# The last tile of a hybrid layer: projection by halves, no state update

## The edit

In the last tile the state update is left out (its result is read by no one): the four `kv` matmuls and VectorE's update. The gate product `aoT` is made in two halves of four feature blocks, each with its own signal. The output projection goes into two banks of `pb` instead of `po`, takes the gMLP half of its inputs first, then transposes the attention half and finishes one column half after the other. Square, norm and add go by column halves; the second half of the add is VectorE's. The store is split into two.

```diff
-        uses += [("sc", t), ..., ("kv0", t), ("kv1", t), ("ag0", t), ("ag1", t)]
+        uses += [("sc", t), ("sp0", t), ("sp1", t), ("bg0", t), ("bg1", t)]
+        uses += [("kv0", t), ("kv1", t)] if more else []
+        uses += [("ag0", t), ("ag1", t)]
-    return uses + [("boT", ntiles - 1)]
+    return uses + [("y0", ntiles - 1), ("y1", ntiles - 1), ("boT", ntiles - 1)]
...
 # SyncE
-        store(ntiles - 1)
+        t = ntiles - 1
+        sy.wait_ge(s_out, t + 1)
+        sy.dma_start(out=out[t * 128:(t + 1) * 128, 0:512], in_=xr[t % NX][:, 0:512]).then_inc(st_out[t % NX], 16)
+        sy.wait_ge(s_yh, 1)
+        sy.dma_start(out=out[t * 128:(t + 1) * 128, 512:1024], in_=xr[t % NX][:, 512:1024]).then_inc(st_out[t % NX], 16)
...
 # TensorE, in attend(t), ahead of the kv matmuls
+            if t + 1 == ntiles:
+                return
...
+        def last_output(t):
+            py = [claim(f"y{hh}", t) for hh in range(2)]
+            for c0 in (0, 4):
+                te.wait_ge(s_al, c0 // 4 + 1)
+                for hh in range(2):
+                    for fc in range(c0, c0 + 4):
+                        te.matmul(py[hh][:, :], lhsT=aoT_[t][:, fc, :], rhs=wo[:, hh, fc, :], start=(fc == 0), stop=False, skip_group_check=True)
+            transposed_bo(t)
+            te.wait_ge(s_boT, t + 1)
+            for hh in range(2):
+                for fc in range(8, 16):
+                    ins = te.matmul(py[hh][:, :], lhsT=boT_[t][:, fc - 8, :], rhs=wo[:, hh, fc, :], start=False, stop=(fc == 15), skip_group_check=True)
+                ins.then_inc(done(f"y{hh}", t), 1)
...
-        transposed_bo(ntiles - 1)
-        output(ntiles - 1)
+        last_output(ntiles - 1)
...
 # ScalarE
-        square_y(ntiles - 1)
+        for hh in range(2):
+            pt = filled(se, f"y{hh}", ntiles - 1)
+            se.activation(out=t2[:, hh * 512:(hh + 1) * 512], in_=pt[:, :], func=AF.Square, accum_out=stat[:, 32 + 3 * hh:33 + 3 * hh]).then_inc(s_ssy, 1)
...
 # VectorE
-            update_state(t)
+            if more:
+                update_state(t)
             normed_o(t)
-        take_boT(ntiles - 1)
-        mean_y(ntiles - 1)
-        normed_y(ntiles - 1)
+
+        t = ntiles - 1
+        take_boT(t)
+        ve.wait_ge(s_ssy, t + 1)
+        ve.tensor_scalar(out=stat[:, 36:37], in0=stat[:, 32:33], scalar1=1.0 / D, scalar2=EPS, op0=ALU.mult, op1=ALU.add).then_inc(s_mh, 1)
+        ve.wait_ge(s_mh, 1)
+        ve.wait_ge(s_ssy, t + 2)
+        ve.tensor_scalar(out=stat[:, 33:34], in0=stat[:, 35:36], scalar1=1.0 / D, scalar2=stat[:, 36:37], op0=ALU.mult, op1=ALU.add).then_inc(s_msy, 1)
+        ve.wait_ge(s_ry, t + 1)
+        for hh in range(2):
+            hc = slice(hh * 512, (hh + 1) * 512)
+            pt = pb[number[f"y{hh}", t] % NB]
+            ve.scalar_tensor_tensor(out=t2[:, hc], in0=pt[:, :], scalar=stat[:, 34:35], in1=pgB[:, hc], op0=ALU.mult, op1=ALU.mult).then_inc(s_yn, 1)
+        ve.wait_ge(s_yn, t + 2)
+        ve.wait_ge(ld_xr[t % NX], 16 * (t // NX + 1))
+        ve.tensor_tensor(out=xr[t % NX][:, 512:1024], in0=xr[t % NX][:, 512:1024], in1=t2[:, 512:1024], op=ALU.add).then_inc(s_yh, 1)
...
 # GpSimd
-            gated_a(t)
-        root_y(ntiles - 1)
-        add_y(ntiles - 1)
+            if t + 1 < ntiles:
+                gated_a(t)
+
+        t = ntiles - 1
+        ge.wait_ge(s_u1, t + 1)
+        for hh in range(2):
+            gs = slice(4 * hh, 4 * hh + 4)
+            ge.wait_ge(s_sgT, 2 * t + hh + 1)
+            ge.tensor_tensor(out=aoT_[t][:, gs, :], in0=uT[:, gs, :], in1=sgT[:, gs, :], op=ALU.mult).then_inc(s_al, 1)
+        root_y(t)
+        ge.wait_ge(s_yn, t + 1)
+        ge.wait_ge(ld_xr[t % NX], 16 * (t // NX + 1))
+        ge.tensor_tensor(out=xr[t % NX][:, 0:512], in0=xr[t % NX][:, 0:512], in1=t2[:, 0:512], op=ALU.add).then_inc(s_out, 1)
```

More of the change, by code:

```diff
@@ L74, in list_of_uses @@
         uses += [("lr", t + 1)] if more else []
-        uses += [("sc", t), ("sp0", t), ("sp1", t), ("bg0", t), ("bg1", t), ("kv0", t), ("kv1", t), ("ag0", t), ("ag1", t)]
+        uses += [("sc", t), ("sp0", t), ("sp1", t), ("bg0", t), ("bg1", t)]
+        uses += [("kv0", t), ("kv1", t)] if more else []
+        uses += [("ag0", t), ("ag1", t)]
         uses += [("gl", t + 1)] if more else []
-    return uses + [("boT", ntiles - 1)]
+    return uses + [("y0", ntiles - 1), ("y1", ntiles - 1), ("boT", ntiles - 1)]
 def build_nc(ntiles=NT):
@@ L209, in build_nc @@
     s_o, s_sso, s_mso, s_ro, s_bo, s_boT = sem("o_psum"), sem("sso"), sem("mso"), sem("ro"), sem("bo"), sem("boT")
+    s_al, s_mh, s_yh = sem("aoT_last_halves"), sem("y_last_mean_half"), sem("y_last_halves")
     s_y, s_ssy, s_msy, s_ry, s_yn, s_out = sem("y_psum"), sem("ssy"), sem("msy"), sem("ry"), sem("yn"), sem("out_tile")
@@ L307, in sp_program @@
                 load_xr(t + 1)
-        store(ntiles - 1)
+        t = ntiles - 1
[3 more added lines that the diff above has]
+        sy.dma_start(out=out[t * 128:(t + 1) * 128, 512:1024], in_=xr[t % NX][:, 512:1024]).then_inc(st_out[t % NX], 16)
         for i in range(NX):
-            sy.wait_ge(st_out[i], 16 * len(range(i, ntiles, NX)))
+            sy.wait_ge(st_out[i], 16 * (len(range(i, ntiles, NX)) + (1 if i == (ntiles - 1) % NX else 0)))
     def pe_program():
```

## The computation

```python
h = rmsnorm(x, pre_g);  z = h @ w_in         # x: (8, 2048, 1024); z is split into
# a_u, a_v, a_gate (1024 each), b_q, b_k (512 each), b_v, b_gate (1024 each), b_lr (16)
a_out = chunked_sgu(gelu(a_u), gelu(a_v), ...) * silu(a_gate)   # gMLP half: u * (W_s LN(v) + b)
o     = gla_chunked(b_q, b_k, b_v, log_sigmoid(b_lr @ w_a2 + b_a2) / 16)
        # 4 heads: within a chunk (q k^T) v; between chunks S_t = diag(a_t) S_{t-1} + k_t v_t^T
b_out = rmsnorm_per_head(o) * silu(b_gate)                      # attention half
y     = concat([a_out, b_out]) @ w_out       # (2048 -> 1024)
out   = x + rmsnorm(y, post_g)
```

## Where the time went without the edit

| what | value |
|---|---|
| time, median of 3 | 584.83 us (584.49 to 663.38) |
| profiled execution, time | 583.93 us |
| profiled execution, span of the slowest core | 582.9 us (cores 577.4 to 582.9) |
| PE busy | 522.0 us, 90% |
| DVE, ACT, POOL busy | 276.6, 281.1, 259.6 us |
| chain that ended last | PE 79%, DMA 7%, DVE 4%, POOL 4% |

### One profiled run, no edit

One profiled execution on the slowest core, in us unless ns is written; L12 is line 12 of the kernel. 1 busy time (PEld: TensorE's weight loads), 2 busy tenths in 40 slices (PEclk: granted clock), 3 DMA queues, 4 the chain that ended last, 5 costly groups with the idle time before them and its releaser, 6 DMA issues.

```text
span 582.9 us, 13413 instructions; the slowest of 8 cores (577.4 to 582.9 us)
## 1 busy us (share of the span) xinstructions
PE 522.0 (90%) x5104; PEld 349.5 (60%) x5104; DVE 276.6 (47%) x568; ACT 281.1 (48%) x511; POOL 259.6 (45%) x269
## 2 busy tenths in 40 slices
PE   1799339899979979999999999999999999999983
PEld 1486116588634744857676766757584857676751
DVE  3347026655224254646455554547364636454350
ACT  4253033466404436464646564654556464645530
POOL 4390333335332545353635444544545353635341
PEclk9999759999979979999999999999999999999988
DMA  7999999594021342215322232322322315212010
GB/s 189 171 171 187 172 205 203 74 157 80 1 73 72 91 119 46 93 40 98 56 67 88 57 100 56 98 58 84 73 82 50 103 33 91 55 45 76 1 46 36
DMA packets 42384, 52.45 MB, mean 90 GB/s; under 512 B 31425, under 2 KB 31553, under 8 KB 42322
## 3 DMA queue, kind: packets, MB, share of 16 engines
q1 hardware_dynamic: 37858, 34.79, 22.8%
q0 software_dynamic: 4464, 16.81, 18.5%
HBM read 52.67 MB, written 8.39 MB: 105 GB/s over the span
## 4 chain that ended last, share of the span: by engine, by line
PE 79%; DMA 7%; DVE 4%; POOL 4%; issue 3%; ACT 1%; SPq 0%; DVEq 0%; POOLq 0%; ACTq 0%
PE pb L339 26%; PE pb L328 25%; PE po L433 20%; DMA xn<-x 4%; DMA wi_v<-w_in 2%; PE pb L382 1%; PE po L399 1%; PE pb L350 1%; PE pb L408 1%; PE po L396 1%; DVE bo L751 1%; DMA wreg<-x 1%; POOL xr L944 1%; ACT t L617 1%; PE pb L357 1%
## 5 line engine op out<-in xcount | busy, mean ns | idle before, releaser
L930 POOL TENSOR_TENSOR usg<-usg,t 128x1024 f32<-128x1024 f32 x16 | 37.7, 2355 | 55.2 <-DVE t L785 55.2
L328 PE MATMUL pb<-wi_bg,hT 128*128 128x512 bf16 x256 | 61.8, 397 | 0.0
L328 PE MATMUL pb<-wi_v,hT 128*128 128x512 bf16 x256 | 60.6, 389 | 1.1 <-DMA wi_v<-w_in 1.1
L339 PE MATMUL pb<-hT,wi_au 128*128 128x128 bf16 x1024 | 59.8, 219 | 0.0
L339 PE MATMUL pb<-hT,wi_ag 128*128 128x128 bf16 x1024 | 59.8, 219 | 0.0
L339 PEld LDWEIGHTS pb<-hT,wi_ag 128*128 128x128 bf16 x1024 | 58.4, 98 | 0.3
L328 PE MATMUL pb<-wi_av,hT 128*128 128x512 bf16 x256 | 57.9, 379 | 0.0
L339 PEld LDWEIGHTS pb<-hT,wi_au 128*128 128x128 bf16 x1024 | 57.8, 98 | 0.0
L433 PE MATMUL po<-wreg,aoT 128*128 128x512 bf16 x208 | 50.6, 387 | 2.0 <-POOL aoT L935 1.5
L907 POOL TENSOR_TENSOR edk<-cs 128x256 f32<-128x256 f32 (+1 forms) x48 | 43.9, 944 | 18.4 <-DVE cs L710 18.4
L944 POOL TENSOR_TENSOR xr<-xr,t 128x1024 f32<-128x1024 f32 x16 | 37.6, 2352 | 27.4 <-DVE t L795 27.4
(11 more groups left out here) (150 smaller groups left out, 893.2 us busy)
## 6 DMA issues: line engine op xcount, KB each, us to landing
xr<-x SPq DMA_DIRECT2D x16, 512.0 KB, 4.0
out<-xr SPq DMA_DIRECT2D x16, 512.0 KB, 2.9
xn<-x SPq DMA_DIRECT2D x12, 512.0 KB, 4.3
wreg<-w_out POOLq DMA_DIRECT2D x2, 2048.0 KB, 24.8
wreg<-x SPq DMA_DIRECT2D x4, 512.0 KB, 7.3
wi_v<-w_in POOLq DMA_DIRECT2D x2, 1024.0 KB, 16.6
wi_bg<-w_in POOLq DMA_DIRECT2D x2, 1024.0 KB, 28.7
wi_av<-w_in POOLq DMA_DIRECT2D x2, 1024.0 KB, 30.6
```

Of the source, the lines that this page charges most:

```text
L328: ins = te.matmul(pt[:, :], lhsT=hT[:, c, :], rhs=wi[what][:, c, :], start=(c == 0), stop=(c == 7))
L339: ins = te.matmul(pt[:, j * 128:(j + 1) * 128], lhsT=wi[what][:, c, j * 128:(j + 1) * 128], rhs=hT[:, c, :], start=(c == 0), stop=(c == 7))
L930: ge.tensor_tensor(out=uT[:, :, :], in0=uT[:, :, :], in1=t1, op=ALU.mult).then_inc(s_u1, 1)
```

## On the chip

The kernel now needs 0.65% less time.

The kernel takes 580.31 us (median of 6 runs, 579.88 to 581.01) where the kernel before, run beside it, takes 584.17 us. (Some executions of a program on eight cores are disturbed on a whole die and take much longer, as two of the six of the kernel before did with 613 and 663 us; medians of the kernel before and ratios here leave them out, and with them its median is 584.66 us.) The ratio of the two is 0.9935, with a 95% interval of 0.992 to 0.9949: 0.65% faster, 3.8 us (3.0 to 4.7), within the 2% either way.

The account below looks back on a forecast made before the run. Only the last 25 us count, where TensorE sets the pace, then one chain. Savings of 2.4 us in the projection and about 2 us in the tail, together 4.4, give about 580.4 us from 584.8; range 578.8 to 582.6.

Parts of the forecast that it names:

- a saving of 4.4 us: Last tile: 2.4 us saved in the projection and about 2 us in the tail, taken off 584.8 us.
- The state update, left out of the last tile, hardly gates anything.: Last tile: removing four state matmuls and VectorE's updates hardly matters; no size given.
- TensorE starts 2.9 us earlier.: Last projection: with the first half product done at about 562.6, TensorE starts some 2.9 us earlier, after under 1 us idle.
- The full clock is a large part of the 2.4 us saved in the projection.: Last projection: ends at 571.6 against 574.05, 2.4 us saved, with sixteen gMLP matmuls at full clock in about 3.45 us.
- The transposes behind all gMLP work leave TensorE idle for about 1.5 us.: Mid-projection, last tile: transposes take 0.5 us, then their 1.22 us eviction leaves TensorE idle about 1.5 us, nothing hiding it.
- The tail saves about 2 us up to the end of the add.: Last matmul to end of add, 6.1 us before: column halves of square, norm and add save about 2 us.
- The 0.4 us for the square: Tail: the square of the first bank runs under the second bank's matmuls, saving 0.4 us.
- the first half of the norm lets GpSimd start 0.6 us earlier: Tail: the first half of the norm releases GpSimd 0.6 us earlier.
- its add is 1.2 us shorter: Tail: the add falls from 2.34 to 1.17 us, with VectorE taking the other half.
- Two smaller stores count as zero.: End of the kernel: two smaller stores instead of one were counted as zero gain.
- The strongest way to the other side, half clock through all 32 matmuls.: Last projection: two new gaps keep TensorE at half clock, adding about 6.9 us, ending at 587 us; no separate chance given.

## Looking back

### Why the prediction was right

The prediction was 580.4 us, and 580.31 was measured. Its sum, a saving of 4.4 us, is 3.8 us (3.0 to 4.7) by the measured ratio of 0.9935 and 4.12 us between the slowest cores of the two traces, there counted from the first attention matmul (scores times values) of the last tile. That the time itself came within 0.1 us is luck in part: the 584.8 us from which the sum was taken off is 0.6 us more than the 584.17 us that the kernel before took beside the changed one.

The main cause of the outcome: the gate product in halves lets TensorE begin the last projection 2.84 us earlier, after 0.9 us of idle time, at full clock, and the tail by column halves takes another 1.9 us off what follows (1.42 to the end of the add, 0.46 behind it). With the product in one piece and all the rest of the change kept, the ratio to the kernel before is 1.0012 instead of 0.9935; the gain is gone. The change without its halved tail measured 0.9969 of the kernel before, the halved tail alone 0.9952. The halves need the rest: in the kernel before, the attention output is read from the banks `po`, where the projection is to go, until 6.10 us behind the first attention matmul, and the transposes ahead of the projection end at 6.85, so with its banks and order no projection could have begun at 5.53. Halves in that order were not run.

Point by point:

- *The state update, left out of the last tile, hardly gates anything.* Right: put back into the changed kernel, it moved the end of the projection by 0.12 us (14.80 instead of 14.68). GpSimd's first product waits for the root of the attention norm and not for the gate projection that the four matmuls had pushed back.
- *TensorE starts 2.9 us earlier.* Right, 2.84 us: 5.53 us behind the first attention matmul of the last tile, where the kernel before has 8.37.
- *The full clock is a large part of the 2.4 us saved in the projection.* Right, and larger than it reads. On the cores of before that kept the clock the projection ends only 0.76 us earlier; on those that lost it, 2.2 us. Ten idle-time matmuls added to the kernel before, whose results nobody reads, gave the clock back on all eight cores and made it 0.32% faster, with no part of the change. What the prediction did not see is that only four of eight cores lose the clock, since it read one core; it came out right because the slowest core was one of the four.
- *The transposes behind all gMLP work leave TensorE idle for about 1.5 us.* Right, 1.48 us; with the 0.6 us of the transposes it is why 2.84 us at the start of the projection became 0.76 at its end. With the transposes between the two groups of gMLP matmuls, the projection ended 1.6 us earlier; the ratio to the kernel before was 0.9914 (0.9885 to 0.9944), which does not stand apart from 0.9935 (0.992 to 0.9949).
- *The tail saves about 2 us up to the end of the add.* This is the term that was mis-sized: it is 1.42 us (6.08 to 4.66 behind the last matmul). The 0.4 us for the square came out; from the start of the norm to the end of the add the sum took off 1.8 us, and it was 1.06 (3.83 to 2.77). The sum counted both that the first half of the norm lets GpSimd start 0.6 us earlier and that its add is 1.2 us shorter. But the last add is VectorE's, and that runs behind both halves of the norm (1.41 us for the two, against 1.28 for the whole) and takes 1.19 us. VectorE's chain from the norm to the end of the add is 2.77 us, GpSimd's only 2.22, so the early release of GpSimd buys nothing here.
- *Two smaller stores count as zero.* Also off, the other way: from the end of the add to the end of the core it is 2.31 us on the slowest core instead of 2.77. In the traces of all kernels this stretch took 2.2 to 2.5 us on 36 of the 40 cores with the store in halves and 2.8 to 3.0 on the other four; on the 24 cores with the whole store it took 2.7 to 3.0. No run split the store alone. The two misses, 0.6 and 0.46 us, nearly cancel, so the nearness of the total is partly luck.
- *The strongest way to the other side, half clock through all 32 matmuls.* It did not happen on any core: they took 3.61 us for each sixteen. It was no empty fear, since with the product in one piece, and 3.3 us of idle time instead of 0.9, six of eight cores began the projection at half clock.

On the clock the Trainium skill, "TensorE: Matmul & The Clock Gate", section "What's actually happening", names two levels of the clock, 1.2 and 2.4 GHz, and says that the throttled state is the default, that activity releases it, and that the monitor's window is free-running, so that it does not start with the program's work and the point of change varies. The trace agrees on the two levels (eight matmuls in 1.89 us, one every 0.22, at 2.4 GHz; the first eight of a core that had lost the clock in 3.31 to 3.36, one every 0.43, at 1.2 GHz), and cores with the same idle time did come out differently; that the window is the reason no run here shows.

On the store, the Trainium skill, "DMA: Bandwidth & Descriptors", section "Anatomy of one DMA", puts most of a transfer's fixed cost into its completion rather than its setup; it measured transfers issued by GpSimd, these are SyncE's. The profile fits a large fixed cost: from issue to landing the half stores of the changed kernel took 2.0 to 2.4 us on six cores and 2.6 to 2.8 on two, the last whole store of the kernel before 2.6 to 2.8, so half the bytes save far less than half the time. Where in a transfer that cost lies no run here shows.

### What to carry to other kernels

Where TensorE waits at the end of a kernel for one large elementwise result, cut that result so that the first matmuls can start on a part of it, and see that nothing that is ready later (a bank still being read, another operand's transposes) stands ahead of them: the start moves, and a clock that could have been lost in the wait is kept. Read the clock on every core before pricing it, since the page shows only the slowest. When work is reordered to fill one wait, look for the next operand's transposes and evictions: they belong under matmuls, not behind the last of the independent ones, and when a job is split over two engines, take its end from the engine whose chain ends last, not from the one that starts first.

### What was unexpected of the hardware

With the same instructions and the same idle time, some cores dropped to half clock and some did not: 4 of 8 in the trace of the kernel before, 6 of 8 in that of the kernel before with the halved tail, whose front is the same, and 6 of 8 after 3.3 us of idle time. None of the 32 cores in the traces of the kernels that began the projection after 0.6 to 1.1 us of idle time dropped, nor any of the 8 with the filler, which stood idle for 0.34 us at most. A core that lost the clock ran at half of it for the first eight matmuls or so and had it back for the rest.

The length of the one wait does not tell which. In the kernel before TensorE stood idle for 1.20 us, ran 0.61 us of transposes and stood idle for 1.52 us more, and four of eight cores dropped; the wait of 1.48 us in the middle of the changed kernel's projection came behind 3.6 us of matmuls and the same transposes, and there none dropped, nor any of the 24 cores of the three other kernels with that wait (the changed one with the tail in one piece, with the state update kept, with the product in one piece).

Adding 2.5 us of work that nobody needs (1.03 and 1.46 us of filler) made a kernel 1.9 us faster.
